# One decoder layer on eight cores: first norm's centring on two engines, gate products between the index scores, a turn in another bank, eight products on constants

## The chip, the cores and the metric

The kernel runs on the 8 cores of one Trainium2 chip. The cores don't talk to each other: each computes the whole first half of the layer for all 512 tokens (in its own order of tokens), and from the mixers on only its own 64 tokens. The metric is the device time of one execution in microseconds (us), that of the slowest core; lower is better. Names of engines: PE is TensorE, DVE VectorE, ACT ScalarE, POOL GpSimd, SP the engine that issues the DMAs.

## The reference

A layer of width 1024 for 512 tokens, all in float32:

```python
mod = c_act @ w_ada[l] + b_ada[l]
f1 = swiglu(modulate(x, sh1, sc1), ffn1_w_in[l], ffn1_w_out[l])
x = layer_norm(ALPHA * x + 0.5 * g1[:, None, :] * f1, ln1_g[l], ln1_b[l])
h = modulate(x, sh2, sc2) @ w_mix_in[l]
qa, kv_lat, qi, ki, wi, qb, kv6, gb, gm = jnp.split(h, split_points, axis=-1)
ya = dsa_mixer(qa, kv_lat, qi, ki, wi, kv_norm_g[l], w_kv_up[l], pos)
yb = nsa_mixer(qb, kv6, gb, ..., pos)
gate_a, gate_b = jnp.split(jax.nn.sigmoid(gm), 2, axis=-1)
merged = gate_a * (ya @ w_br_a[l]) + gate_b * (yb @ w_br_b[l])
mix = merged @ w_mix_out[l]
x = layer_norm(ALPHA * x + g2[:, None, :] * mix, ln2_g[l], ln2_b[l])
f2 = swiglu(modulate(x, sh3, sc3), ffn2_w_in[l], ffn2_w_out[l])
x = layer_norm(ALPHA * x + 0.5 * g3[:, None, :] * f2, ln3_g[l], ln3_b[l])
```

`layer_norm` is `(x - mean) * rsqrt(var + 1e-5) * g + b`. The first mixer scores keys with an indexer, `score = sum_h wi_h * relu(qi_h . ki)` over 4 heads, keeps the 128 best keys of each token and attends over these. The second mixer attends over compressed keys (31 blocks), over selected blocks and over a window, and adds the three with gates.

## The kernel before

One program, written engine by engine: each engine's instructions stand in the order of the code, and semaphores are all that ties the engines together. A matmul operand of full float32 precision is made of two parts of a shorter type, `hi` (a copy by ACT) and `lo` (the difference, by DVE or POOL), and a full product is three matmuls: hi.hi, hi.lo, lo.hi (`unit`). Products that need only the core's own 64 tokens (`own_unit`, `own_pair`) are plain float32 products on the loaded tile.

The weights come as a stream of 192 units of 512 KB in the order of `NAMES`. SP issues one DMA for each, in this order, into slots (`raw`, later also `raw_hidden`, `raw_xa`, `raw_inputs` and others, which become free as the stages end). A unit's DMA waits until the unit that had its slot before is consumed. The four `raw_xa` slots are first filled with the gate units `("gm",1,0,0)` to `("gm",1,1,1)`, and their second use is the three `w1` units and the first of the next gate pair; that second fill begins when PE has consumed `("gm",1,0,0)`.

The places of the change:

- **First norm.** PE sums x and x squared over the 1024 rows with a matrix of 1/1024 (L601, L605) into bank 6 (mean) and bank 7. ACT copies the mean to `tmp[2]`, DVE makes 1/std in `tmp[3]`. POOL subtracts the mean from the eight chunks of `xa` (L453), DVE multiplies each by 1/std (L1347), ACT scales and shifts it into `tmp_u` (L932) and copies it to `u_hi`, DVE makes `u_lo` (L1249). PE then multiplies chunk after chunk with two units at once, kv "small" and "lat" (L616 to L618), and with `u_lo` of chunk 0 this can start. `ahead(...)` between the multiplies makes the `lo` part of the unit two further on (L1200).
- **Index scores.** After the kw unit PE makes the scores of 4 heads (L658) into banks 0 and 1 in turn. ACT takes relu of each (L1048), DVE adds them up in `acc` (L1419, L1422) and then finds the 128 largest in 16 rounds (L1393, L1394). The third head waits for relu of the first, the fourth for relu of the second. Behind the scores stand two gate pairs into bank 7, `gate_pair(1, 0)` and `gate_pair(1, 1)`, and then the unit vs.
- **Compressed turn.** The softmax over compressed keys is made on DVE and ACT (`cmp_s`, `cmp_p`), PE turns `cmp_p` (L797) in bank 3, ACT copies it to `cmp_t`. Bank 3 is also where the first probabilities are turned (L759), so that turn waits for the copy.
- **cmp_in.** POOL sets two tiles to zero (L458) before the compress inputs are written into them.

The code's own loop of the first norm on DVE, ahead of the functions below:

```python
for k in range(DC):
    if k == CUT_AT:
        ahead(U[("out", 2, DC - 1)])
    dve.wait_ge(centred, k + 1)
    tt(xa[:, k, :], xa[:, k, :], tmp[3][:, :], ALU.mult).then_inc(t_ready, 1)
    if k >= 2:
        input_lo(1, k - 2)
```

Of the kernel before, what the change touches and what calls it, by code (L numbers as in the profile page):

```python
# [25 lines left out]
ALU = mybir.AluOpType  # L26
# [3 lines left out]
P = 128  # L30
# [30 lines left out]
ADA_LAG = 3  # L61

CUT_AT = 3

GROUPS = [range(0, 8), range(8, 16), range(16, FC)]
STRIPS2 = [(s * W, min(W, FF - s * W)) for s in range((FF + W - 1) // W)]
# [99 lines left out]
def decoder_layer(nc, x_t, c_row, w_ada_t, vecs, consts, rope_tab, small_w, stream, out):  # L166
    ctx = ExitStack()
    with ctx:
# [122 lines left out]
        consts_ready, row_ready, c_spread, c_ready, ada_done, mod_ready = (  # L291
            sem(n) for n in ("consts_ready", "row_ready", "c_spread", "c_ready", "ada_done", "mod_ready"))

        ub_ready, uh_ready, u_ready, t_ready, centred = (sem(n) for n in ("ub_ready", "uh_ready", "u_ready", "t_ready", "centred"))

        silu_done, hmul_done, hh_done, h_ready = (sem(n) for n in ("silu_done", "hmul_done", "hh_done", "h_ready"))
        xa_ready, z_done, sq_done, added_done, sum_ready = (sem(n) for n in ("xa_ready", "z_done", "sq_done", "added_done", "sum_ready"))
# [138 lines left out]
        @block.gpsimd  # L436
        def _(pool):
            tt = nc.gpsimd.tensor_tensor
            nc.gpsimd.memset(one_row[:, :], 1.0).then_inc(row_ready, 1)
            nc.gpsimd.memset(ones_d[:, :], 1.0 / D).then_inc(consts_ready, 1)  # L440
            nc.gpsimd.memset(ones_r[:, :], 1.0 / P).then_inc(consts_ready, 1)
            nc.gpsimd.memset(warm[:, :], 1.0).then_inc(consts_ready, 1)
            nc.gpsimd.memset(eps[:, :], EPS).then_inc(consts_ready, 1)
            nc.gpsimd.memset(v_cmp[:, :, :], 0.0).then_inc(consts_ready, 1)

            pool.wait_ge(con_loaded, 32)
            nc.gpsimd.tensor_copy(ident_b[:, :], ident).then_inc(consts_ready, 1)
            nc.gpsimd.tensor_copy(two_b[:, :], two[:T, :]).then_inc(consts_ready, 1)
            nc.gpsimd.tensor_copy(causal_b[:, :], causal).then_inc(consts_ready, 1)

            pool.wait_ge(mean_ready, 1)
            for k in range(DC):
                tt(xa[:, k, :], xa[:, k, :], tmp[2][:, :], ALU.subtract).then_inc(centred, 1)  # L453


            pool.wait_ge(units_done, U[("kv", "small")])
            for t in range(2):
                nc.gpsimd.memset(cmp_in[t][:, :, :, :], 0.0).then_inc(cmp_zeroed, 1)  # L458

            def residual(p, x):  # L460

                g, b = (aff[:, 4 * p + n, :].unsqueeze(2).to_broadcast([P, DC, T]) for n in (2, 3))
                tt(res[:, :, :], x, g, ALU.mult).then_inc(res_scaled, 1)
                pool.wait_ge(res_scaled, p + 1)
                tt(res[:, :, :], res[:, :, :], b, ALU.add).then_inc(res_ready, 1)

            pool.wait_ge(t_ready, DC)
            residual(0, xa[:, :, OWN])
            pool.wait_ge(u_ready, 2 * DC)
            tt(us[:, :, :], u_hi[:, :, OWN].bitcast(F32), u_lo[:, :, OWN].bitcast(F32), ALU.add).then_inc(us_ready, 1)  # L470

            def unit_lo(u):
                pool.wait_ge(hi_ready, HI_COUNT[u])
                hi, lo = parts(u)
                tt(lo[:, :], raw[SLOT[u]][:, :], hi[:, :].bitcast(F32), ALU.subtract).then_inc(lo_ready_pool, 1)

            for n in ("kc", "vc", "vs"):
                unit_lo(U[("kv", n)])

            def compress_input(t):  # L480

                src, done = (kc, vc)[t], 8 * t
                if t == 0:
                    pool.wait_ge(key_roped, 2)
                else:
                    pool.wait_ge(kv_evac, KV_NTH["vc"])
                pool.wait_ge(cmp_zeroed, t + 1)
                for par in range(2):
                    for g in range(2):
                        rows = slice(g * HD, (g + 1) * HD)  # L490
                        x = src[rows, :].rearrange("p (i l a) -> p a l i", i=S // 16, l=8, a=2)
                        for half in range(2):
                            to = cmp_in[t][par * HD:(par + 1) * HD, half * 8:(half + 1) * 8, g, :NC]
                            pe_v = pe_tab[t][rows, par, half * 8:(half + 1) * 8].unsqueeze(2).to_broadcast([HD, 8, NC])
                            tt(to, x[:, par, :, half:half + NC], pe_v, ALU.add).then_inc(cmp_in_ready, 1)
                            done += 1
                            pool.wait_ge(cmp_in_ready, done)

            compress_input(0)
            unit_lo(U[("kv", "vw")])  # L500
            compress_input(1)
# [3 lines left out]
        def _(pe):  # L505
# [99 lines left out]
                mm(bank[6 + n][:, :], ones_d[:, :], of[:, :] if n else of, start=False, stop=True).then_inc(stats_done, 1)  # L605


            pair = [U[("kv", "small")], U[("kv", "lat")]]
            for u in pair:
                wait_lo(pe, u)  # L610
# [41 lines left out]
            for h in range(NI):  # L652
                rows = slice((h % 2) * HD, (h % 2 + 1) * HD)
                if h < 2:
                    pe.wait_ge(kv_evac, KV_NTH[("kc", "vc")[h]])
                else:
                    pe.wait_ge(relu_done, h - 1)
                mm(bank[h % 2][:T, :], q_i[rows, h // 2, :], ki2[rows, :], start=True, stop=True).then_inc(logits_done, 1)  # L658
            gate_pair(1, 0)
            gate_pair(1, 1)  # L660
            pe.wait_ge(kv_std, 1)
            kv_unit("vs")
            gate_pair(1, 2)
# [84 lines left out]
            def turns(i):  # L748
                pe.wait_ge(p_scaled, i + 1)
                if i >= 2:  # L750
                    pe.wait_ge(t_read, i - 1)
                elif i == 0:
                    pe.wait_ge(hid_ready, 1)
                    pe.wait_ge(cs_read, 1)
                else:
                    pe.wait_ge(hid_read, 3)
                for t in range(KT):
                    keys = slice(t * P, (t + 1) * P)
                    last = nc.tensor.transpose(bank[3 + i % 2][:, keys], probs[i % PROBS][:, keys], ident)  # L759
                last.then_inc(t_done, 1)  # L760

            def values(p):
# [2 lines left out]
                ps = (bank[5] if kind == "a" else bank[6])[:, half * P:(half + 1) * P]  # L765
                if p == 0:
                    pe.wait_ge(cmp_read, 5)
                if p == 4:
                    pe.wait_ge(cmp_read, 5)
                first, last_of = kind in "as", kind in "aw"  # L770
# [21 lines left out]
            for i in range(N_ITEMS + VALUE_LAG):  # L792
                if i < N_ITEMS and i % 2 == 0:
                    scores(i // 2)
                if i == 2:
                    pe.wait_ge(cs_scaled, 1)
                    nc.tensor.transpose(bank[3][:, P:2 * P], cmp_p[:, :, :].rearrange("p a i -> p (a i)"), ident).then_inc(cs_turned, 1)  # L797
                if 0 <= i - TURN_LAG < N_ITEMS:
                    turns(i - TURN_LAG)
                j = i - VALUE_LAG  # L800
# [84 lines left out]
        def _(act):  # L885
# [225 lines left out]
            for i in range(N_ITEMS + VALUE_LAG):  # L1111
# [3 lines left out]
                    exps(i)  # L1115
                if i == 2:
                    act.wait_ge(cs_turned, 1)
                    copy(cmp_t[:, :], bank[3][:, P:2 * P]).then_inc(cs_read, 1)
                if i == 8 + VALUE_LAG:
                    y_move(1)  # L1120
            y_move(0)
# [58 lines left out]
        def _(dve):  # L1180
# [159 lines left out]
            nc.vector.tensor_scalar(tmp[3][:, :], tmp[3][:, :], 0.0, EPS, ALU.max, ALU.add).then_inc(var_ready, 1)  # L1340
            dve.wait_ge(std_ready, 1)
            step(nc.vector.reciprocal(tmp[3][:, :], tmp[3][:, :]))
            for k in range(DC):
                if k == CUT_AT:
                    ahead(U[("out", 2, DC - 1)])
                dve.wait_ge(centred, k + 1)
                tt(xa[:, k, :], xa[:, k, :], tmp[3][:, :], ALU.mult).then_inc(t_ready, 1)  # L1347
                if k >= 2:
                    input_lo(1, k - 2)
            for k in range(DC - 2, DC):  # L1350
# [318 lines left out]
```

## Time and profile before

| | us |
|---|---|
| median of 3 runs | 620.55 |
| lowest, highest | 618.9, 697.91 |
| profiled execution, its own time | 616.47 |
| span of its slowest core (core 2) | 614.0 |
| spans of the eight cores | 608.2 to 614.0 |

| engine | busy, share of the span | instructions |
|---|---|---|
| PE | 571.6 us, 93% | 2731 |
| DVE | 337.1 us, 55% | 526 |
| ACT | 206.8 us, 34% | 319 |
| POOL | 42.6 us, 7% | 46 |

142.63 MB are moved by DMA, nearly all of it loads. The span is what lies between the first and the last instruction of a core; the execution's own time is 2.5 us more. All rows below are of core 2 unless they say otherwise, and their times are us from the start of the span.

### The profile page before, as it was taken

Reading aid. Unit: us, or ns where it says so; the run is one execution under the profiler, and the core shown is the slowest. Engines: PE = TensorE matmul, PEld = TensorE weight load, DVE = VectorE, ACT = ScalarE, POOL = GpSimd, SP = SyncE. Lnnn points to the kernel's source line nnn. Section 1 sums busy time; section 2 is a strip of 40 time slices with the busy share of each in tenths; the row PEclk is TensorE's granted clock in tenths of the full one; section 3 lists DMA queues with packets and bytes.
Section 4 is the critical chain, followed back from the end, with each engine's and each line's share of the span. In section 5 each row is a group of like instructions: output and inputs, shape, how many; then the busy total and the mean of one; then the engine's idle time right before and its main releaser. Section 6 shows DMA issues by size and latency. Waiting matters only on the chain.

```text
span 614.0 us, 7047 instructions; the slowest of 8 cores (608.2 to 614.0 us)
## 1 busy us (share of the span) xinstructions
PE 571.6 (93%) x2731; PEld 403.9 (66%) x2731; DVE 337.1 (55%) x526; ACT 206.8 (34%) x319; POOL 42.6 (7%) x46
## 2 busy tenths in 40 slices
PE   3998999999999999999999999389989989999995
PEld 1876788888888888888888878177535636443431
DVE  3767545655565666556657377775769574220002
ACT  3344553212232223221233234557334266241110
POOL 0000000000000000000000000644640000000000
PEclk9999999999999999999999999779979999999998
DMA  7989944855764665666577333308749999999993
GB/s 196 356 289 315 335 173 167 241 171 211 239 217 162 247 237 193 245 223 199 196 239 241 102 106 135 137 18 293 234 124 310 320 335 330 319 337 342 305 340 112
DMA packets 40069, 142.63 MB, mean 232 GB/s; under 512 B 4578, under 2 KB 4834, under 8 KB 40036
## 3 DMA queue, kind: packets, MB, share of 16 engines
q1 hardware_dynamic: 40036, 142.18, 69.6%
q8 instruction: 22, 0.36, 0.2%
q14 instruction: 11, 0.09, 0.1%
HBM read 141.90 MB, written 0.26 MB: 232 GB/s over the span
## 4 chain that ended last, share of the span: by engine, by line
PE 80%; DMA 5%; DVE 5%; ACT 2%; issue 1%; DVEq 0%; ACTq 0%
PE bank L522 19%; PE bank L524 18%; PE bank L523 18%; PE bank L545 13%; DMA raw<-stream 3%; DMA ada<-w_ada_t 2%; PE bank L688 1%; PE bank L759 1%; PE bank L777 1%; PE bank L738 1%; PE bank L616 1%; DVE xa L1347 1%; PE bank L814 1%; PE bank L617 1%; PE bank L618 1%
## 5 line engine op out<-in xcount | busy, mean ns | idle before, releaser
L1200 DVE TENSOR_TENSOR w_lo<-raw,w_hi 128x1024 fp32r<-128x1024 f32 x71 | 86.8, 1225 | 122.1 <-ACT w_hi L896 122.0
L896 ACT ACTIVATE w_hi<-raw 128x1024 fp32r<-128x1024 f32 x75 | 79.1, 1057 | 186.4 <-PE bank L524 173.5
L522 PE MATMUL bank<-u_hi,w_hi 128*128 128x512 f32 x336 | 131.4, 391 | 0.7 <-ACT tmp L952 0.7
L523 PE MATMUL bank<-u_lo,w_hi 128*128 128x512 f32 x336 | 130.8, 389 | 0.0
L524 PE MATMUL bank<-u_hi,w_lo 128*128 128x512 f32 x336 | 130.7, 389 | 0.0
L1223 DVE SCALAR_TENSOR_TENSOR ada<-ada,c_act 128x1024 f32<-128x1024 f32 x72 | 86.5, 1219 | 7.6 <-ACT c_act L943 7.0
L522 PEld LDWEIGHTS bank<-u_hi,w_hi 128*128 128x128 f32 x336 | 63.1, 188 | 17.7 <-issue 3.6
L524 PEld LDWEIGHTS bank<-u_hi,w_lo 128*128 128x128 f32 x336 | 63.1, 188 | 13.2
L523 PEld LDWEIGHTS bank<-u_lo,w_hi 128*128 128x128 f32 x336 | 63.1, 188 | 13.0
L522 PE MATMUL bank<-h_hi,w_hi 128*128 128x512 f32 x176 | 69.1, 393 | 1.2 <-DVE h_lo L1280 1.1
L523 PE MATMUL bank<-h_lo,w_hi 128*128 128x512 f32 x176 | 68.5, 389 | 0.0
L524 PE MATMUL bank<-h_hi,w_lo 128*128 128x512 f32 x176 | 68.5, 389 | 0.0
L522 PEld LDWEIGHTS bank<-h_hi,w_hi 128*128 128x128 f32 x176 | 33.0, 188 | 9.9 <-DVE h_lo L1280 2.4
L524 PEld LDWEIGHTS bank<-h_hi,w_lo 128*128 128x128 f32 x176 | 33.0, 188 | 7.0
L523 PEld LDWEIGHTS bank<-h_lo,w_hi 128*128 128x128 f32 x176 | 33.0, 188 | 6.8
L453 POOL TENSOR_TENSOR xa<-xa,tmp 128x512 f32<-128x512 f32 x8 | 11.4, 1462 | 314.9 <-ACT tmp L896 314.9
L545 PE MATMUL bank<-raw,us 128*64 128x512 f32 (+1 forms) x124 | 33.1, 584 | 0.0
L572 PE MATMUL bank<-u_hi,w_hi 128*128 128x512 f32 x64 | 18.3, 433 | 11.3 <-ACT w_hi L896 11.2
L896 ACT ACTIVATE h_hi<-tmp 128x512 fp32r<-128x512 f32 x22 | 13.9, 633 | 37.5 <-DVE tmp L1276 37.5
L576 PE MATMUL bank<-u_lo,w_hi 128*128 128x512 f32 x64 | 25.7, 401 | 0.0
L577 PE MATMUL bank<-u_hi,w_lo 128*128 128x512 f32 x64 | 25.5, 399 | 0.0
L572 PEld LDWEIGHTS bank<-u_hi,w_hi 128*128 128x128 f32 x64 | 12.6, 205 | 17.6 <-ACT w_hi L896 15.0
(265 smaller groups left out, 630.1 us busy)
## 6 DMA issues: line engine op xcount, KB each, us to landing
raw<-stream SPq DMA_DIRECT2D x127, 512.0 KB, 8.3
ada<-w_ada_t SPq DMA_DIRECT2D x72, 512.0 KB, 5.7
raw_inputs<-stream SPq DMA_DIRECT2D x20, 512.0 KB, 16.8
raw_xa<-stream SPq DMA_DIRECT2D x16, 512.0 KB, 14.0
raw_hidden<-stream SPq DMA_DIRECT2D x12, 512.0 KB, 13.9
raw_sources<-stream SPq DMA_DIRECT2D x8, 512.0 KB, 18.1
raw_tmp<-stream SPq DMA_DIRECT2D x8, 512.0 KB, 15.8
xa<-x_t SPq DMA_DIRECT2D x8, 256.0 KB, 11.3
```

The costliest lines, as they stand in the source:

```text
L453: tt(xa[:, k, :], xa[:, k, :], tmp[2][:, :], ALU.subtract).then_inc(centred, 1)
L522: mm(psum[:, :], hi[:, w], x_hi[:, k, :], start=k == 0, stop=False)
L523: mm(psum[:, :], hi[:, w], x_lo[:, k, :], start=False, stop=False)
L524: last = mm(psum[:, :], lo[:, w], x_hi[:, k, :], start=False, stop=k == count - 1)
L545: last = mm(psum[rows_of(half), :w], x[:, k, :], raw[SLOT[u]][:, j * w:(j + 1) * w], start=k == 0, stop=k == chunks - 1)
L572: mm(bank[j][:, :], hi[:, cols[j]], u_hi[:, k, :], start=k == 0, stop=False)
L576: mm(bank[j][:, :], hi[:, cols[j]], u_lo[:, k, :], start=False, stop=False)
L577: last = mm(bank[j][:, :], lo[:, cols[j]], u_hi[:, k, :], start=False, stop=k == DC - 1)
L616: mm(bank[i][:, :], hi[:, w], u_hi[:, k, :], start=k == 0, stop=False)
L896: return nc.scalar.activation(to, of, ACT.Copy, scale=scale)
L1200: tt(lo[:, :], raw[SLOT[u]][:, :], hi[:, :].bitcast(F32), ALU.subtract).then_inc(lo_ready, 1)
L1223: nc.vector.scalar_tensor_tensor(out=w, in0=w, scalar=1.0, in1=c_act[:, :], op0=ALU.mult, op1=ALU.mult, accum_out=mod[:, a:a + 1]).then_in ...
```

## The change

The first norm's centring: POOL subtracts the mean from the first four chunks only; DVE does the other four from bank 6, each one right behind the multiply of the chunk four places ahead of it. POOL's zeroing of `cmp_in` moves from behind the centring to behind `us`. Behind the sums of the norm PE makes eight plain products of `ones_d` and the causal table into bank 2, which nobody reads. The two gate pairs move between the second and the third index score. The compressed turn goes to bank 5 instead of bank 3: the first turn of probabilities then waits only until DVE has read bank 3 (`cs_max`), and the wait for the copy (`cs_read`) moves to the first values that use `cmp_t`.

```diff
+POOL_CHUNKS = 4
...
             pool.wait_ge(mean_ready, 1)
-            for k in range(DC):
+            for k in range(POOL_CHUNKS):
                 tt(xa[:, k, :], xa[:, k, :], tmp[2][:, :], ALU.subtract).then_inc(centred, 1)
-
-
-            pool.wait_ge(units_done, U[("kv", "small")])
-            for t in range(2):
-                nc.gpsimd.memset(cmp_in[t][:, :, :, :], 0.0).then_inc(cmp_zeroed, 1)
...
             tt(us[:, :, :], u_hi[:, :, OWN].bitcast(F32), u_lo[:, :, OWN].bitcast(F32), ALU.add).then_inc(us_ready, 1)
+
+            pool.wait_ge(units_done, U[("kv", "small")])
+            for t in range(2):
+                nc.gpsimd.memset(cmp_in[t][:, :, :, :], 0.0).then_inc(cmp_zeroed, 1)
...
+            for _ in range(8):
+                mm(bank[2][:, :], ones_d[:, :], causal, start=True, stop=True)
+
...
                 else:
+                    if h == 2:
+                        gate_pair(1, 0)
+                        gate_pair(1, 1)
                     pe.wait_ge(relu_done, h - 1)
                 mm(bank[h % 2][:T, :], q_i[rows, h // 2, :], ki2[rows, :], start=True, stop=True).then_inc(logits_done, 1)
-            gate_pair(1, 0)
-            gate_pair(1, 1)
...
                 elif i == 0:
                     pe.wait_ge(hid_ready, 1)
-                    pe.wait_ge(cs_read, 1)
+                    pe.wait_ge(cs_max, 1)
...
                 if p == 0:
                     pe.wait_ge(cmp_read, 5)
+                if p == 1:
+                    pe.wait_ge(cs_read, 1)
...
-                    nc.tensor.transpose(bank[3][:, P:2 * P], cmp_p[:, :, :].rearrange("p a i -> p (a i)"), ident).then_inc(cs_turned, 1)
+                    nc.tensor.transpose(bank[5][:, P:2 * P], cmp_p[:, :, :].rearrange("p a i -> p (a i)"), ident).then_inc(cs_turned, 1)
...
-                    copy(cmp_t[:, :], bank[3][:, P:2 * P]).then_inc(cs_read, 1)
+                    copy(cmp_t[:, :], bank[5][:, P:2 * P]).then_inc(cs_read, 1)
...
+            def centre(k):
+                tt(xa[:, k, :], xa[:, k, :], bank[6][:, :], ALU.subtract).then_inc(centred_here, 1)
+
             for k in range(DC):
                 if k == CUT_AT:
                     ahead(U[("out", 2, DC - 1)])
-                dve.wait_ge(centred, k + 1)
+                if k < POOL_CHUNKS:
+                    dve.wait_ge(centred, k + 1)
+                else:
+                    dve.wait_ge(centred_here, k + 1 - POOL_CHUNKS)
                 tt(xa[:, k, :], xa[:, k, :], tmp[3][:, :], ALU.mult).then_inc(t_ready, 1)
+                if k + POOL_CHUNKS < DC:
+                    centre(k + POOL_CHUNKS)
                 if k >= 2:
                     input_lo(1, k - 2)
```

DVE in the first norm, before, from the reciprocal of std to the second `u_lo`:

```order
L1342 RECIPROCAL tmp_96<-tmp_96 128x512 [waits std_ready]
L1347 TENSOR_TENSOR xa<-xa,tmp_96 128x512 [waits centred,dve_step]
L1347 TENSOR_TENSOR xa<-xa,tmp_96 128x512 [waits centred] x2
L1249 TENSOR_TENSOR u_lo<-tmp_93,u_hi 128x512 [waits uh_ready]
L1200 TENSOR_TENSOR w_lo_91<-raw_59,w_hi_88 128x1024 [waits hi_ready]
L1347 TENSOR_TENSOR xa<-xa,tmp_96 128x512 [waits centred]
L1249 TENSOR_TENSOR u_lo<-tmp_94,u_hi 128x512 [waits uh_ready]
```

The same stretch of DVE now (the lines of the multiply, of the new centring, of `u_lo` and `w_lo` are 1361, 1352, 1257 and 1208):

```order
L1350 RECIPROCAL tmp_96<-tmp_96 128x512 [waits std_ready]
L1361 TENSOR_TENSOR xa<-xa,tmp_96 128x512 [waits centred,dve_step]
L1352 TENSOR_TENSOR xa<-xa,bank 128x512
L1361 TENSOR_TENSOR xa<-xa,tmp_96 128x512 [waits centred]
L1352 TENSOR_TENSOR xa<-xa,bank 128x512
L1361 TENSOR_TENSOR xa<-xa,tmp_96 128x512 [waits centred]
L1352 TENSOR_TENSOR xa<-xa,bank 128x512
L1257 TENSOR_TENSOR u_lo<-tmp_93,u_hi 128x512 [waits uh_ready]
L1208 TENSOR_TENSOR w_lo_91<-raw_59,w_hi_88 128x1024 [waits hi_ready]
L1361 TENSOR_TENSOR xa<-xa,tmp_96 128x512 [waits centred]
L1352 TENSOR_TENSOR xa<-xa,bank 128x512
L1257 TENSOR_TENSOR u_lo<-tmp_94,u_hi 128x512 [waits uh_ready]
```

Three centrings have come in ahead of the first `u_lo`, and one ahead of the second.

PE at the index scores, before (`q_i` and `ki` are the index queries and keys, `raw_xa` and `us` the operands of the gate pairs, the last row is the first product of the unit vs):

```order
L658 MATMUL bank<-ki_121,q_i 64x512 [waits kv_evac,ki_dup,q_roped]
L658 MATMUL bank<-ki_121,q_i 64x512 [waits kv_evac]
L658 MATMUL bank<-ki_121,q_i 64x512 [waits relu_done] x2
L545 MATMUL bank<-raw_xa_64,us 64x512 [waits raw_loaded15]
L545 MATMUL bank<-raw_xa_65,us 64x512 [waits raw_loaded16]
L545 MATMUL bank<-raw_xa_64,us 64x512
L545 MATMUL bank<-raw_xa_65,us 64x512
L545 MATMUL bank<-raw_xa_66,us 64x512 [waits raw_loaded17]
L545 MATMUL bank<-raw_xa_67,us 64x512 [waits raw_loaded18]
L545 MATMUL bank<-raw_xa_66,us 64x512
L545 MATMUL bank<-raw_xa_67,us 64x512
L522 MATMUL bank<-u_hi,w_hi_89 128x512 [waits lo_ready_pool,kv_std]
```

The same place on PE now:

```order
L666 MATMUL bank<-ki_121,q_i 64x512 [waits kv_evac,ki_dup,q_roped]
L666 MATMUL bank<-ki_121,q_i 64x512 [waits kv_evac]
L547 MATMUL bank<-raw_xa_64,us 64x512 [waits raw_loaded15]
L547 MATMUL bank<-raw_xa_65,us 64x512 [waits raw_loaded16]
L547 MATMUL bank<-raw_xa_64,us 64x512
L547 MATMUL bank<-raw_xa_65,us 64x512
L547 MATMUL bank<-raw_xa_66,us 64x512 [waits raw_loaded17]
L547 MATMUL bank<-raw_xa_67,us 64x512 [waits raw_loaded18]
L547 MATMUL bank<-raw_xa_66,us 64x512
L547 MATMUL bank<-raw_xa_67,us 64x512
L666 MATMUL bank<-ki_121,q_i 64x512 [waits relu_done] x2
L524 MATMUL bank<-u_hi,w_hi_89 128x512 [waits lo_ready_pool,kv_std]
```

The eight gate products now stand ahead of the two scores that wait for relu.

## Rows read from the trace of the kernel before

**Rows 1.** The page, DMA share in 40 slices of the span

```profile
DMA  7989944855764665666577333308749999999993
```

**Rows 2.** Busy times, PE's granted clock, DMA share and GB/s, 460 to 600 us

```profile
core 2: us, PE busy (x) PEld busy (x) DVE busy (x) ACT busy (x) POOL busy (x), PEclk, DMA share, GB/s
460.00:600.00 140.00, 135.17 (x887) 65.10 (x887) 50.42 (x123) 48.53 (x106) 0.00 (x0) 1.00 1.00 326
```

**Rows 3.** Timeline of SP, cores 2, 7 and 0: start, duration, line, transfer

```profile
457.06 2.72 SPq L405 DMA_DIRECT2D raw_xa<-stream  x4
...
611.38 0.82 SPq L433 DMA_DIRECT2D out<-zsq  x2
...
452.62 2.63 SPq L405 DMA_DIRECT2D raw_xa<-stream  x4
...
605.59 0.82 SPq L433 DMA_DIRECT2D out<-zsq  x2
...
457.04 2.87 SPq L405 DMA_DIRECT2D raw_xa<-stream  x4
...
611.23 0.82 SPq L433 DMA_DIRECT2D out<-zsq  x2
```

**Rows 4.** Busy times of core 0, 500 to 504 us, columns as in rows 2

```profile
500.00:504.00 4.00, 4.00 (x17) 1.59 (x16) 1.40 (x5) 1.27 (x3) 0.00 (x0) 0.50 1.01 353
```

**Rows 5.** Waits of PE: whom for, us in total, times, longest

```profile
PE bank L616 <- DVE u_lo L1249: 12.0, 1, 12.0
...
PE bank L759 <- ACT cmp_t L896: 2.7, 1, 2.7
PE bank L658 <- ACT tmp L1048: 2.7, 1, 2.7
```

**Rows 6.** Timeline of DVE and, last, POOL in the first norm

```profile
388.98 0.69 DVE L1339 TENSOR_TENSOR tmp<-bank,tmp 128x512 f32<-128x512 f32 x1 [2.60 <-ACT tmp L991]
...
394.21 4.61 DVE L1347 TENSOR_TENSOR xa<-xa,tmp 128x512 f32<-128x512 f32 x3
...
401.56 0.68 DVE L1347 TENSOR_TENSOR xa<-xa,tmp 128x512 f32<-128x512 f32 x1
402.16 0.68 DVE L1249 TENSOR_TENSOR u_lo<-tmp,u_hi 128x512 fp32r<-128x512 f32 x1
...
406.95 0.68 DVE L1347 TENSOR_TENSOR xa<-xa,tmp 128x512 f32<-128x512 f32 x1
...
389.76 3.95 POOL L453 TENSOR_TENSOR xa<-xa,tmp 128x512 f32<-128x512 f32 x3
```

**Rows 7.** A plain product (chain of waits), and busy times around the norm's products

```profile
427.90 0.86 PE bank L641 x2
...
388.70:400.60 11.90, 0.00 (x0) 0.00 (x0) 10.86 (x8) 5.30 (x8) 11.90 (x9) 0.65 0.40 159
400.60:405.90 5.30, 5.25 (x12) 4.12 (x13) 5.10 (x8) 3.49 (x6) 1.13 (x2) 0.50 0.01 3
405.90:414.00 8.10, 8.10 (x37) 6.73 (x36) 4.32 (x6) 3.81 (x7) 4.12 (x3) 1.00 0.12 15
```

**Rows 8.** Timeline of PE and, last, ACT at the index scores

```profile
447.21 1.07 PE L658 MATMUL bank<-ki,q_i 64*64 64x512 f32 x4
450.98 2.44 PE L658 MATMUL bank<-ki,q_i 64*64 64x512 f32 x4 [2.69 <-ACT tmp L1048]
453.35 5.51 PE L545 MATMUL bank<-raw_xa,us 128*64 128x512 f32 x16
...
464.47 3.65 PE L545 MATMUL bank<-raw,us 128*64 128x512 f32 x16
...
450.33 1.07 ACT L1048 ACTIVATE tmp<-bank 64x512 f32<-64x512 f32 x2
```

**Rows 9.** Timeline of DVE, from the mask to the compressed scores

```profile
483.24 0.68 DVE L1435 TENSOR_TENSOR mask_a<-acc,con 64x512 bf16<-64x512 f32 x1
493.18 0.36 DVE L1440 TENSOR_TENSOR cmp_s<-bank,con 128x64 f32<-128x64 f32 x2 [9.25 <-PE bank L788]
```

More of the change, by code:

```diff
@@ L292, in decoder_layer @@
             sem(n) for n in ("consts_ready", "row_ready", "c_spread", "c_ready", "ada_done", "mod_ready"))
-        ub_ready, uh_ready, u_ready, t_ready, centred = (sem(n) for n in ("ub_ready", "uh_ready", "u_ready", "t_ready", "centred"))
+        ub_ready, uh_ready, u_ready, t_ready, centred, centred_here = (
+            sem(n) for n in ("ub_ready", "uh_ready", "u_ready", "t_ready", "centred", "centred_here"))
         silu_done, hmul_done, hh_done, h_ready = (sem(n) for n in ("silu_done", "hmul_done", "hh_done", "h_ready"))
```

## The prediction

> **What bounds the kernel now.** I read four views. The page's row of DMA shares comes first [rows 1]: it is at 7 to 9 in most of the last sixteen slices, and from 460 to 600 us the DMA engines are busy at share 1.00 with 326 GB/s [rows 2]. TensorE (PE) also looks full there, 135 of 140 us, so which of the two is the bound has to be found elsewhere. So what happens late on PE counts only through the moment at which the stream starts its unbroken run.
>
> That moment shows on SP's queue [rows 3]: the second use of the four raw_xa slots starts at 457.06 us, as soon as PE has consumed `("gm",1,0,0)`, and the output is issued at 611.38, 154.3 us later. Core 7 restarts at 452.62 and stores at 605.59, 153.0 later; core 0 restarts at 457.04 and stores at 611.23, 154.2 later. Core 0 does this although its PE ran at the lower clock, 0.50 of full speed (1.2 GHz), from 500 to 504 us [rows 4]. The reader is to see from this that the stream of weights is the bound from the restart on: the time after the restart is nearly a constant, that a delay of PE in the attention stage does not lengthen it, and that a restart one us earlier ends the kernel one us earlier. Before 457 the end is set by PE, which never waits for data there.
>
> The waits of PE are the third view [rows 5]: 12.0 us for the first `u_lo` of the first norm (L616), 2.7 for relu (L658), 2.7 for `cmp_t` (L759). Two of these lie before the restart, one behind it. The change touches all three.
>
> **Part 1, norm: centring shared.** VectorE (DVE) has std at 394.2 and then runs three multiplies in 4.61 us, 1.54 each; beside no POOL work the same multiply takes 0.68 and the next starts 0.60 later [rows 6]. POOL centres eight chunks, from 388.5 on, the fourth done at 393.7 (389.76 + 3.95). In the changed order POOL stops there, before the first multiply. Ahead of the first `u_lo` DVE then has three multiplies and three centrings, each centring with one operand in PSUM; the nearest row for that is L1339, 0.69 beside a working POOL. Six starts of 0.61 and 0.68 for `u_lo` itself give 394.2 + 3.7 + 0.7 = 398.6, against PE's start at 400.6 before: 2.0 earlier. Bounds: at 0.69 a piece 399.0 (1.6 earlier); if nothing of the slow multiplies went away, six at 1.54 and `u_lo` at 0.68 end at 404.1, PE 3.5 later than before. I take the first, since no POOL operation is left beside them.
>
> The Trainium skill, GPSIMD Engine Reference, section 1, says that GpSimd shares its SBUF interfaces with VectorE and gets in the way of VectorE instructions that read two tensors from SBUF. By that rule the multiplies return to 0.68 and the centrings with their PSUM operand were never exposed, which is the first of these values; the 0.69 of L1339 beside POOL [rows 6] agrees with it.
>
> The later chunks gain less, because the fourth centring lies between them: the last multiply started at 406.95 [rows 6]; now 1.9 (as the fourth one) less 0.6, so about 405.6, 1.3 earlier. The last `u_lo` follows, by about 410.
>
> **Part 2, eight products in PE's wait.** One plain product of this size took 0.86 us [rows 7], so eight last 6.9, from 388.7 to 395.5. They end 3.1 us before PE is wanted at 398.6, so they delay nothing; if they were twice as long (half clock) they would end at 402.4 and cost 1.8 against before. Their use could be the clock. Before, the granted clock was 0.65 over the wait, 0.50 (1.2 GHz) from 400.6 to 405.9, 1.00 (2.4 GHz) from there to 414.0, where the pair of units ends [rows 7]. What is left is an idle stretch of 3.1 us, and the trace has a bracket for it: after idling 2.7 us ahead of L658 PE came back at half speed on core 2, two logit products in 2.44 us against 1.07 for the two ahead [rows 8], while the idle 2.7 us ahead of L759 left core 2 at 1.00 (the mean over 460 to 600) [rows 2]. So 3.1 us may go either way, and over eight cores some will fall; the slowest core decides. The pair of units costs 6 products a chunk: at half clock 6 x 0.43 = 2.6 us (12 in 5.25), at full 1.36 (37 in 8.10, with those that overlap) [rows 7]. If the clock has fallen: first chunk to 401.2, second from 401.6 to 404.2, six more chunks at full clock, 8.2 us, end near 412.4, against 414.0 or a little more before: 1.7 earlier. If it held, DVE's last `u_lo` decides and the end is 411.7: 2.4 earlier. If it rises later than before, 0.9 earlier. I take 1.7, bounds 0.9 and 2.4.
>
> The zeroing of `cmp_in` moves on POOL behind `us`. It now stands in front of the kc difference (L475), which waited for ACT anyway; two memsets have room there, and `us` itself is no later. Nothing for that.
>
> **Part 3, gate pairs between index scores.** Before: scores 0 and 1 take 1.07 us from 447.21 on, then PE waits 2.7 us for relu, makes scores 2 and 3 in 2.44, the two gate pairs in 5.44 (partly at half speed), and `vs` starts at 458.9 (453.35 + 5.51) [rows 8]. From the end of score 1 (448.3) this is 10.6 us. After: the gate pairs need no relu and their data is there since the first use of the slots; at full clock sixteen records take 3.65 us, as the pairs at 464.47 do [rows 8], so they end at 451.9. Relu 0 and 1 are done by 451.4 (450.33 + 1.07) [rows 8], so no wait is left, and scores 2 and 3 take 1.1. `vs` starts 4.7 us after 448.3: **5.9 earlier**. On a core whose clock had not fallen there the gain is only the wait and little more, 2.7 to 3.3. The slowest cores are those that fell (core 2: 614.0), so 5.9 with 3.3 as lower bound.
>
> Who is queued behind: score 3 ends at 453.0 instead of 453.4, so relu, `acc` and the 16 rounds of the top-k on DVE do not move. DVE has finished the mask at 483.9 (483.24 + 0.68) and idles 9.25 us for the compressed scores [rows 9]; with PE 5.9 earlier against DVE's chain, 3.4 of this are left. That is the cover of this part.
>
> For the stream: `("gm",1,0,0)` is consumed at 450.1 instead of about 457, so SP restarts 6.9 earlier; but the next refill waits for gate pair (1,2), which follows `vs` and so moves by 5.9. Five units of 512 KB at 326 GB/s last 8 us, the refill comes about 10 us behind the restart, so the one us between 6.9 and 5.9 becomes a gap of the DMA. Worth: 5.9.
>
> **Part 4, compressed turn in bank 5.** PE's first turn no longer waits for ACT's copy of `cmp_t`. That is up to 2.7 us on PE [rows 5], behind the restart, where core 0's slow PE cost nothing [rows 4]. Below zero I exclude it: the copy is only waited for later, by the first values. I take 0, bounds 0 and -2.7.
>
> **The sum.** 1.7 + 5.9 + 0 = 7.6 us. The profiled execution took 616.47 (span 614.0), so 608.9. The median shown is 620.55, 4.1 more; moved by the same 7.6 it is **613.0**. Own range of this case: 0.9 + 3.3 = 4.2 to 2.4 + 6.9 = 9.3 us, so 611.3 to 616.4.
>
> **Rivals.**
> - *PE counts behind the restart too.* For it: PE is busy from 460 to 600 as the DMA is, 135 of 140 us [rows 2]. Against: 154.2 us on core 0 in spite of its clock. Then 2.7 more, and with the clock held in the norm 0.7 more: 620.55 - 11.0 = 609.6. Chance 0.14; to pass 2% (608.1) every term must reach its upper bound, a third of this case.
> - *Part of it does not arrive:* the multiplies stay slow (the row's 1.54 is not POOL's doing), PE starts the norm's products 3.5 later, and the gate gain alone is left: 5.9 - 3.5 = 2.4, 618.1; or the change does not do what it says in the gate part, since other cores set the end, 3.3 + 0 = 3.3, 617.2. Against: the same multiply at 0.68 once POOL had finished. Chance 0.15, at 617.5.
> - *Slower: the stream itself gets longer.* Now the cores restart spread over 4.4 us (452.62 to 457.06) [rows 3]; with the wait gone they restart close together, and all share the memory from the first unit on. Price: 154.3 us x p. At p = 4.9% the 7.6 us are gone; at 8% the kernel takes 12.3 more, 625. Against: all eight already stream at once for 140 us at a constant 154 us. Chance 0.05.
>
> The Trainium skill, HBM Reference, section Specifications (TRN2), gives about 358 GB/s for each core of a pair. By this figure the present 326 GB/s leave the stream some room rather than being about to fall, which speaks against that last case; no sum above uses it.
>
> **How the numbers follow.** Forecast 0.66, rivals 0.14, 0.15, 0.05. The range 608.0 to 618.5 holds the forecast's own range, the second rival and most of the first; outside are the slower case and the far end of the first. A change of 2% (12.4 us) is about what a measurement of this kernel can tell from none: faster by more 0.06, within 0.90, slower by more 0.04.
>
> **What would show it.** In the changed kernel's profile: the wait at the first product of the pair, from the end of the eight products, near 3.1 us; multiplies at 0.68; `vs` about 4.7 us behind score 1 and no wait for relu on PE; SP's restart some 8 to 9 us earlier with about 155 us to the output; DVE's wait for the compressed scores near 3.4 us. It is wrong if the time from restart to output changes by more than 2 us, or if DVE's wait vanishes and the top-k chain has become the bound.

## The result, and the profile after

| | before | changed |
|---|---|---|
| median | 619.75 us (4 runs) | 613.2 us (4 runs) |
| ratio to before | 1 | 0.9895, 95% interval 0.9859 to 0.9931 |
| profiled execution, its own time | 616.47 us | 611.8 us |
| span of the slowest core | 614.0 us | 609.8 us (core 4) |
| spans of the eight cores | 608.2 to 614.0 | 604.3 to 609.8 |

The ratio is 6.5 us of 619.75, with its interval 4.3 to 8.7. Repeated beside other kernels the changed kernel gave 0.9888 (0.9871 to 0.9906) of before. It is faster, by half of what would be a clear change at 2%. In some executions the cores of one die show a lower clock and take longer: they count in the medians and are left out of the ratios, but for a few that are only about 1% longer (three of ten in turn_only; its other seven have a median of 615.6 us against 615.8 of before).

The waits of PE in the changed kernel, core 4, answer to [rows 5]:

```profile
PE bank L621 <- DVE u_lo L1257: 4.2, 2, 3.1
...
PE bank L765 <- DVE tmp L1486: 1.1, 1, 1.1
```

The wait for the first `u_lo` is 3.1 us and a second one has come, the wait for relu is gone from the list, and the first turn of probabilities waits 1.1 us for DVE's scaling of the probabilities instead of 2.7 for ACT's `cmp_t`.

The first norm on DVE, and the four centrings of POOL, core 4 (answers to [rows 6]; L1361 is the multiply, L1352 the new centring, L1257 `u_lo`):

```profile
394.54 0.69 DVE L1361 TENSOR_TENSOR xa<-xa,tmp 128x512 f32<-128x512 f32 x1
395.14 0.68 DVE L1352 TENSOR_TENSOR xa<-xa,bank 128x512 f32<-128x512 f32 x1
...
398.14 0.68 DVE L1257 TENSOR_TENSOR u_lo<-tmp,u_hi 128x512 fp32r<-128x512 f32 x1
...
405.60 0.68 DVE L1361 TENSOR_TENSOR xa<-xa,tmp 128x512 f32<-128x512 f32 x1
...
388.86 5.19 POOL L455 TENSOR_TENSOR xa<-xa,tmp 128x512 f32<-128x512 f32 x4 [316.86 <-ACT tmp L904]
```

POOL has finished at 394.05, before the first multiply, and every multiply takes 0.68 to 0.69 us. PE at the same place, with the granted clock of core 4 and, below, of core 2 (columns as in [rows 2]):

```profile
388.84 7.03 PE L611 MATMUL bank<-con,ones_d 128*128 128x512 f32 x16
398.97 0.47 PE L621 MATMUL bank<-u_hi,w_hi 128*128 128x512 f32 x1 [3.10 <-DVE u_lo L1257]
...
400.19 0.50 PE L623 MATMUL bank<-u_hi,w_lo 128*128 128x512 f32 x1
401.82 0.80 PE L621 MATMUL bank<-u_hi,w_hi 128*128 128x512 f32 x1 [1.12 <-DVE u_lo L1257]
...
397.20:401.80 4.60, 1.72 (x6) 1.05 (x6) 4.60 (x8) 3.02 (x6) 0.00 (x0) 0.84 0.00 0
401.80:407.00 5.20, 5.18 (x12) 4.13 (x13) 4.82 (x8) 4.59 (x8) 0.64 (x1) 0.50 0.00 0
```

```profile
401.80:407.00 5.20, 4.78 (x21) 3.61 (x20) 4.81 (x7) 4.53 (x8) 2.27 (x2) 1.00 0.00 0
```

After 3.10 us of idling core 4 began the first chunk at 2.4 GHz (0.47 us for its first product, 0.39 for those behind it). Its clock fell in the last product of this chunk (0.50 us instead of 0.39), before the next wait, of 1.12 us, began, and stayed at 1.2 GHz (0.50) until about 407. On core 1 it fell earlier in the chunk, in its third product, and again before the second wait:

```profile
398.51 0.47 PE L621 MATMUL bank<-u_hi,w_hi 128*128 128x512 f32 x1 [3.10 <-DVE u_lo L1257]
...
399.05 0.53 PE L623 MATMUL bank<-u_hi,w_lo 128*128 128x512 f32 x1
399.38 0.63 PE L621 MATMUL bank<-u_hi,w_hi 128*128 128x512 f32 x1
```

Core 2 never lost it. Core 3 came out of the same 3.10 us at 1.2 GHz:

```profile
400.43 0.77 PE L621 MATMUL bank<-u_hi,w_hi 128*128 128x512 f32 x1 [3.10 <-DVE u_lo L1257]
...
400.40:402.00 1.60, 1.57 (x4) 1.31 (x5) 1.60 (x3) 0.08 (x1) 0.00 (x0) 0.50 0.00 0
402.00:404.00 2.00, 2.00 (x7) 1.16 (x6) 2.00 (x5) 1.47 (x3) 0.00 (x0) 0.66 0.00 0
404.00:406.00 2.00, 2.00 (x11) 1.58 (x10) 1.80 (x4) 2.00 (x4) 0.00 (x0) 1.00 0.00 0
```

but it was back at 2.4 GHz before 404 (2.9 us behind the start of the pair), and its pair took 13.3 us like that of core 2 (14.9 to 15.0 on cores 0 and 4).

At the index scores (core 4, answers to [rows 8]):

```profile
447.06 1.07 PE L666 MATMUL bank<-ki,q_i 64*64 64x512 f32 x4
448.06 3.65 PE L547 MATMUL bank<-raw_xa,us 128*64 128x512 f32 x16
451.65 1.07 PE L666 MATMUL bank<-ki,q_i 64*64 64x512 f32 x4
```

From score 0 to the end of score 3 there is no idle time, the gate pairs are as quick as those elsewhere, and score 3 ends 4.6 us behind score 1. The queue of SP on core 4, and DVE's wait for the compressed scores on that core (answers to [rows 3] and [rows 9]):

```profile
450.03 2.68 SPq L407 DMA_DIRECT2D raw_xa<-stream  x4
...
607.23 0.82 SPq L435 DMA_DIRECT2D out<-zsq  x2
```

```profile
DVE cmp_s L1456 <- PE bank L796: 2.8, 1, 2.8
```

On the eight cores the second fill of raw_xa begins at 446.7 to 450.0 us instead of 452.6 to 457.1, and DVE still waits 2.8 to 4.2 us for PE.

To compare kernels without the scatter between cores I cut each core's time at four points that its timelines show: the start of the last sum of the first norm (387.66 on core 2 before), the end of the pair of units (414.09), the second fill of raw_xa (457.06), and the output (611.38). Mean of the eight cores, with the lowest and highest:

| kernel | sums to end of pair | end of pair to second fill | second fill to output |
|---|---|---|---|
| before | 26.1 (25.5 to 26.9) | 42.2 (40.3 to 43.0) | 154.4 (153.0 to 155.6) |
| changed | 24.7 (24.3 to 26.0) | 36.1 on all | 156.4 (155.0 to 158.3) |
| changed, again | 24.7 (24.3 to 26.0) | 36.1 on all | 155.1 (153.9 to 156.3) |
| gate_only | 26.2 (25.5 to 26.6) | 36.1 on all | 155.3 (154.5 to 157.3) |
| norm_only | 24.3 (24.3 to 24.4) | 41.5 (40.3 to 42.0) | 154.2 (153.5 to 155.8) |
| turn_only | 26.0 (25.3 to 26.8) | 41.6 (40.3 to 43.0) | 153.7 (152.3 to 155.1) |
| products_only | 26.1 (25.3 to 26.8) | 41.9 (40.3 to 43.0) | 154.1 (153.0 to 154.9) |
| no_products | 24.7 (24.4 to 25.0) | 36.1 on all | 155.4 (154.1 to 157.5) |
| products_11 | 24.4 (24.3 to 24.4) | 36.1 on all | 155.7 (153.9 to 157.2) |
| products_11, again | 24.3 (24.3 to 24.4) | 36.1 on all | 155.5 (154.7 to 156.8) |
| delay_late | 24.7 (24.3 to 25.8) | 36.1 on all | 155.1 (154.2 to 156.6) |
| delay_early | 24.6 (24.3 to 25.9) | 39.7 on all | 155.1 (154.5 to 156.3) |
| gates_first | 24.4 (24.3 to 24.4) | 36.1 on all | 155.2 (153.6 to 157.5) |
| pool_5 | 23.7 on all | 36.1 on all | 155.1 (154.3 to 156.5) |

The mean of the changed kernel, again, adds up to 216.0 us, that of before to 222.7: 6.8 us less, as in the ratio.

### The profile page after: what moved, and what is told of

The parts are those of the page before. It is cut to its first block, busy times and chain, and to the rows that moved or that the text cites. A ratio compares the mean times of both kernels' runs of the same rounds, so it can differ in the third digit from the quotient of the medians.

```text
span 609.8 us, 7080 instructions; the slowest of 8 cores (604.3 to 609.8 us)
## 1 busy us (share of the span) xinstructions
PE 577.6 (95%) x2747; PEld 406.3 (67%) x2747; DVE 334.6 (55%) x530; ACT 206.7 (34%) x319; POOL 36.0 (6%) x42
## 4 chain that ended last, share of the span: by engine, by line
PE 80%; DVE 5%; DMA 3%; ACT 2%; issue 2%; DVEq 0%; ACTq 0%
PE bank L524 19%; PE bank L525 18%; PE bank L526 18%; PE bank L547 14%; DMA raw<-stream 3%; PE bank L694 1%; PE bank L785 1%; PE bank L765 1%; PE bank L822 1%; PE bank L621 1%; PE bank L558 1%; ACT w_hi L904 1%; PE bank L622 1%; PE bank L623 1%; PE bank L744 1%
## 5 line engine op out<-in xcount | busy, mean ns | idle before, releaser
L526 PEld LDWEIGHTS bank<-u_hi,w_lo 128*128 128x128 f32 x336 | 63.1, 188 | 13.1
L455 POOL TENSOR_TENSOR xa<-xa,tmp 128x512 f32<-128x512 f32 x4 | 5.2, 1322 | 316.9 <-ACT tmp L904 316.9
```

The lines of the kernel that those rows point to most:

```text
L526: last = mm(psum[:, :], lo[:, w], x_hi[:, k, :], start=False, stop=k == count - 1)
```

## The experiments

The ratios are to the kernel before, of runs on the same chip.

**The four parts, each alone in the kernel before.** `gate_only` has this edit and nothing else:

```diff
                 else:
+                    if h == 2:
+                        gate_pair(1, 0)
+                        gate_pair(1, 1)
                     pe.wait_ge(relu_done, h - 1)
...
-            gate_pair(1, 0)
-            gate_pair(1, 1)
```

> The kernel before with only the two gate pairs moved between the second and third index score. Theory A (the stream of weights is the bound from SP's second fill of raw_xa on, and the part is worth its shift of PE): the fill starts about 7 us earlier and the kernel is 5.9 us faster, ratio about 0.9905; PE has no wait for relu there. Theory B (the stream gets longer as the cores restart closer together): the fill still starts 7 us earlier, but the time from it to the output grows by more than the 1 us that the first refill costs, and only 3 to 4.5 us arrive.

Measured: 0.9907 (0.9864 to 0.9949), 5.7 us of 616. The way to the second fill is 36.1 us on every core, 6.9 less than on the cores that had been slowest, and from the fill to the output it is 0.9 longer in the mean. Theory A holds in both terms; the change carries nearly all of its gain here. SP's queue in this kernel, core 2:

```profile
448.95 2.52 SPq L405 DMA_DIRECT2D raw_xa<-stream  x4
...
606.24 0.82 SPq L433 DMA_DIRECT2D out<-zsq  x2
```

`norm_only` has the shared centring and POOL's later zeroing:

```diff
-            for k in range(DC):
+            for k in range(POOL_CHUNKS):
                 tt(xa[:, k, :], xa[:, k, :], tmp[2][:, :], ALU.subtract).then_inc(centred, 1)
...
                 tt(xa[:, k, :], xa[:, k, :], tmp[3][:, :], ALU.mult).then_inc(t_ready, 1)
+                if k + POOL_CHUNKS < DC:
+                    centre(k + POOL_CHUNKS)
```

> The kernel before with only the centring shared by POOL and DVE and the zeroing of cmp_in moved on POOL. Theory A: the first u_lo is ready about 1.9 us earlier, but PE then works at 1.2 GHz until DVE is no longer the limit, and 1.3 to 1.7 us of it arrive: ratio 0.9975. Rival: the multiplies get no faster, because their 1.54 us had nothing to do with POOL; then PE starts 3.5 us later and the kernel is about 3 us slower.

Measured: 0.9963 (0.9917 to 1.0008), 2.3 us, with 1.000 at the edge of the interval. The trace is clearer than the time of the whole: sums to end of pair is 24.3 instead of 26.1, 1.8 less, on all eight cores. The rival (multiplies no faster) is out.

`turn_only`:

```diff
-                    nc.tensor.transpose(bank[3][:, P:2 * P], cmp_p[:, :, :].rearrange("p a i -> p (a i)"), ident).then_inc(cs_turned, 1)
+                    nc.tensor.transpose(bank[5][:, P:2 * P], cmp_p[:, :, :].rearrange("p a i -> p (a i)"), ident).then_inc(cs_turned, 1)
...
-                    pe.wait_ge(cs_read, 1)
+                    pe.wait_ge(cs_max, 1)
...
+                if p == 1:
+                    pe.wait_ge(cs_read, 1)
```

> The kernel before with only the compressed turn in bank 5. Theory A (the stream is the bound there): PE's 2.7 us wait for cmp_t goes or shrinks to 1 us, and the time does not change, ratio 1.000 within 0.002. Theory C (PE counts behind the restart too): 1.6 to 2.7 us faster, ratio 0.996 to 0.9975.

Measured: 1.0029 (0.999 to 1.0067). PE's wait is 1.1 us instead of 2.7, here in the waits of core 6:

```profile
PE bank L759 <- DVE tmp L1472: 1.1, 1, 1.1
```

and nothing of the 1.6 us arrives in the ratio. Theory C is out: its 0.9975 lies outside the interval. The time from fill to output in the one trace, 153.7 against 154.4, can't tell, as it is 154.1 and 154.2 in the two other kernels whose order behind the scores is that of before.

`products_only`:

```diff
+            for _ in range(8):
+                mm(bank[2][:, :], ones_d[:, :], causal, start=True, stop=True)
```

> The kernel before with only the eight plain products on constants in PE's wait of the first norm. They end 5.1 us before the first u_lo. Theory A: the granted clock falls in those 5.1 us as it does now in 12, and nothing changes: ratio 1.000. Rival: the clock is still at 2.4 GHz when the pair of units begins, and up to 2.5 us are gained there, ratio 0.996.

Measured: 1.0005 (0.9949 to 1.006). This interval alone doesn't exclude the rival's 0.996; the trace does: on all eight cores the clock fell within the 5.1 us, the first product of the pair takes 0.76 to 0.77 us, and the pair takes as long as before (13.1 against 13.2 us in the mean).

**How many products.** `after_again` is the changed kernel unedited, as the standard:

> The changed kernel again, as the standard for the other runs of this call. Ratio to before 0.988 to 0.991.

Measured: 0.9888 (0.9871 to 0.9906). `no_products` takes the loop out:

```diff
-            for _ in range(8):
-                mm(bank[2][:, :], ones_d[:, :], causal, start=True, stop=True)
```

> The changed kernel without the eight products. Theory A: PE idles 10 us ahead of the pair of units, the clock is at 1.2 GHz for all of its first 5 us on every core, and the pair ends about 0.7 us later than with them on a core that came back at 2.4 GHz, the same on one that did not; the kernel is 0 to 1 us slower than the changed kernel. Rival: the products are most of the norm's gain, and without them 2 us or more are lost.

Measured: 0.9907 (0.9878 to 0.9935), which does not differ from the standard. PE came back at 1.2 GHz, here core 2:

```profile
398.43 0.77 PE L618 MATMUL bank<-u_hi,w_hi 128*128 128x512 f32 x1 [9.97 <-DVE u_lo L1254]
```

yet sums to end of pair is 24.7, the same mean as with eight products. (norm_only has the same norm and no products either, and took 24.3 on all eight cores: there the clock was back within 4.5 us of the start of the pair, here on seven cores only after 5.3 to 6.0.) `products_11`:

```diff
-            for _ in range(8):
+            for _ in range(11):
```

> The changed kernel with eleven products instead of eight: they end 0.5 us before the first u_lo instead of 3.1. Theory A: the granted clock stays at 2.4 GHz on all cores through the pair of units, DVE becomes its limit, the pair ends 1.0 to 1.6 us earlier than with eight and the kernel gains as much. Rival: the idle 1.1 us between the first chunks lets the clock fall all the same, and nothing is gained.

Measured: 0.9889 (0.9874 to 0.9904), and 0.988 (0.9861 to 0.99) when it was run again:

> The kernel with eleven products again, as the standard for gates_first and pool_5. Ratio 0.989.

The wait is 0.53 us (core 3):

```profile
388.17 9.60 PE L611 MATMUL bank<-con,ones_d 128*128 128x512 f32 x22
398.30 0.47 PE L621 MATMUL bank<-u_hi,w_hi 128*128 128x512 f32 x1 [0.53 <-DVE u_lo L1257]
```

and the clock held on all eight cores: the pair ends after 24.4 us on the mean, at most 24.4. Theory A was right on the clock and wrong on its worth: 0.4 us in the mean and 1.6 on the two cores that had lost it for long, not 1.0 to 1.6 on all, and the whole kernel does not show it. With the clock held the pair takes 13.3 to 13.4 us on all cores, of which PE's own work is eight chunks of 1.36, 10.9 us: the rest is waiting for DVE.

**Does PE count behind the second fill?** `delay_late` puts four plain products on PE in the hidden units of the last part:

```diff
+                if s == 2:
+                    for _ in range(4):
+                        mm(bank[6][:, :], ones_d[:, :], causal, start=True, stop=True)
```

> The changed kernel with four more plain products (3.4 us) on PE ahead of the third strip of the last layer's hidden units, behind SP's second fill of raw_xa; their result is read by nobody. Theory A (the stream is the bound there): no change, within 0.5 us. Theory C (PE counts there): 2.5 to 3.4 us slower than the changed kernel.

`delay_early` puts the same four ahead of the fill:

```diff
                     if h == 2:
+                        for _ in range(4):
+                            mm(bank[7][:, :], ones_d[:, :], causal, start=True, stop=True)
                         gate_pair(1, 0)
```

> The changed kernel with four more plain products (3.4 us) on PE between the second index score and the moved gate pairs, ahead of SP's second fill of raw_xa; the gate pairs overwrite their result. Theory A (PE's way to the second fill is what counts): from the end of the first pair of units to the fill 39.5 us instead of 36.1, and the kernel 3.4 us slower than the changed one, ratio to before 0.994. Rival (the stream makes it good, as some of its 24 us behind the fill are idle): 1 us or less is lost, ratio 0.990.

Measured: late 0.9883 (0.9866 to 0.99) against 0.9888 without, so 3.4 us of PE cost nothing; early 0.9952 (0.9936 to 0.9969), 0.64% or 3.9 us more than the standard. The rows of both on PE, the late one on core 1 and the early one on core 7, and SP's queue on that core 7:

```profile
547.07 3.70 PE L878 MATMUL bank<-con,ones_d 128*128 128x512 f32 x8
```

```profile
446.92 3.70 PE L664 MATMUL bank<-con,ones_d 128*128 128x512 f32 x8
...
452.51 2.69 SPq L407 DMA_DIRECT2D raw_xa<-stream  x4
...
608.76 0.82 SPq L435 DMA_DIRECT2D out<-zsq  x2
```

The same four products take the same 3.7 us in the trace. Early, the way to the fill grows from 36.1 to 39.7 and the time behind it does not shrink; late, neither changes. Where the late delay goes is seen on core 2, in the last turn of a hidden strip, first in the changed kernel, then in delay_late:

```profile
574.61 0.44 PE L558 MATMUL bank<-con,strip 128*128 128x128 f32 x2
```

```profile
580.59 0.44 PE L558 MATMUL bank<-con,strip 128*128 128x128 f32 x2
```

Behind the fill these are 127.9 and 131.7 us, while the output comes at 155.0 and 155.3: PE still is 3.8 us late at the last stage of products and makes it good there, where the changed kernel waits for loads. This is the shown core of the case: up to the second fill PE sets the time, from then on the stream does. The cover is small, though: in the changed kernel PE has a wait for the stream near the end on all eight cores (0.8 to 2.7 us listed), in delay_late on one (0.4). A longer delay was not tried.

**Two attempts at a faster kernel,** both with eleven products. `gates_first` also moves the gate pairs (1,2) and (1,3) ahead of the unit vs, in `NAMES` and on PE, and on ACT the sigmoid of these gates ahead of the copy of vs (not shown):

```diff
-    names += [("kv", "kw")] + [("gm", 1, i, s) for i in range(2) for s in range(2)]
-    names += [("kv", "vs")] + [("gm", m, i, s) for m, i in ((1, 2), (1, 3), (0, 0), (0, 1)) for s in range(2)]
+    names += [("kv", "kw")] + [("gm", 1, i, s) for i in range(4) for s in range(2)]
+    names += [("kv", "vs")] + [("gm", 0, i, s) for i in range(2) for s in range(2)]
...
-            kv_unit("vs")
             gate_pair(1, 2)
             gate_pair(1, 3)
+            pe.wait_ge(kv_std, 1)
+            kv_unit("vs")
```

> With eleven products, and the gate pairs (1,2) and (1,3) too ahead of the unit vs, in the stream as on PE. It frees the slots of the next refill 5 us earlier, where the DMA engines stand at share 0.5 to 0.6 eight to twelve us behind the fill. Theory A: the time from the fill to the output goes from about 155.3 back to 154.5, so 0.5 to 1 us faster than products_11, ratio 0.988. Rival: the gap only moves behind vs and nothing is gained, or ACT waits for the later vs unit and delays the kc copy.

Measured: 0.9871 (0.9853 to 0.9889), the lowest ratio of all, but products_11 beside it gave 0.988 (0.9861 to 0.99), and the intervals overlap. The DMA share behind the fill, in three stretches of 8, 4 and 8 us, first products_11 (the second run, core 2), then gates_first (core 3):

```profile
447.51:455.51 8.00, 8.00 (x36) 4.91 (x32) 7.38 (x11) 2.39 (x5) 1.76 (x2) 1.00 0.86 226
455.51:459.51 4.00, 4.00 (x19) 1.18 (x18) 3.83 (x8) 2.34 (x6) 0.00 (x0) 1.00 0.67 225
459.51:467.51 8.00, 8.00 (x40) 4.54 (x41) 7.62 (x18) 4.54 (x9) 0.00 (x0) 1.00 0.92 302
```

```profile
449.76:457.76 8.00, 8.00 (x36) 3.02 (x33) 7.35 (x12) 4.27 (x7) 0.53 (x1) 1.00 0.87 259
457.76:461.76 4.00, 4.00 (x20) 3.27 (x19) 3.83 (x9) 0.00 (x0) 0.00 (x0) 1.00 1.01 263
461.76:469.76 8.00, 8.00 (x40) 4.53 (x39) 7.62 (x17) 4.93 (x13) 0.00 (x0) 1.00 0.77 272
```

The gap at 0.67 is filled and another opens behind vs, at 0.77; over the 20 us the share is 0.86 instead of 0.85 on these two cores. In the mean of the eight cores 6.75 MB arrive in the first 24 us instead of 6.38, worth 1.1 us of stream, but the fill-to-output time shrank by 0.3 only. In this trace the stream ran at 327 GB/s between 24 and 130 us behind the fill, against 330 in products_11, which over 106 us is about the missing 0.8; why it ran slower is open.

`pool_5` gives POOL five chunks:

```diff
-POOL_CHUNKS = 4
+POOL_CHUNKS = 5
```

> With eleven products, and POOL centres five chunks instead of four, so that its fifth centring runs beside DVE's first multiply. Theory A: this multiply takes 1.2 us again instead of 0.68, one centring of 0.61 less is left on DVE ahead of the last u_lo; both cancel, the pair of units ends within 0.3 us of products_11, ratio 0.989.

Only two of its six executions can be compared (607.6 and 608.5 us), too few for a ratio. Its trace says that the expectation missed: sums to end of pair is 23.7 us, 0.7 less than with four. The fifth centring does slow the first multiply,

```profile
393.95 1.27 DVE L1361 TENSOR_TENSOR xa<-xa,tmp 128x512 f32<-128x512 f32 x1
395.15 0.68 DVE L1352 TENSOR_TENSOR xa<-xa,bank 128x512 f32<-128x512 f32 x1
```

by 0.6, which makes the first chunk later, but it takes a centring out of the row between the later chunks, and those decide when DVE is the limit of the pair.

## Why the prediction was right

**The sum** was 7.6 us, as 613.0; the median is 613.2 and the ratio says 6.5 (4.3 to 8.7). That the median was met to 0.2 us is in part luck: the sum is 1.1 too large against this ratio, 0.7 against the repeat's (0.9888 of 619.75 is 6.9). In the one profiled execution the slowest core gained only 4.2 us, because cores 0, 4 and 7 had a longer end of the stream (below) and cores 0 and 4 were the two that lost the clock for longest.

**What bounds the kernel:** shown. The two delays of equal length, early and late, test what the trace of before could only suggest. That trace suggests it once more in the chain of work that ended last (core 2), where a load is the piece that all else waits for near the end:

```profile
585.85 1.55 PE bank L545 x7
587.40 17.31 DMA raw<-stream
```

**Part 1, norm.** The working gave PE's start 2.0 us earlier; from the start of PE's last sum it is 11.0 us instead of 13.0, 2.0 earlier. The last multiply, worked out as 1.3 earlier, is 1.7 earlier (17.6 us behind that sum instead of 19.3). POOL as the reason of the slow multiplies is shown twice: they are at 0.68 without it, and in pool_5 the one that runs beside POOL is at 1.27 again. The Trainium skill's rule, GPSIMD Engine Reference, section 1, agrees with both, and with the new centring of one PSUM operand at 0.68; no run here had the centring itself beside a working POOL, and the nearest row is L1339 of before, at 0.69.

**Part 2, products.** This is the term that was mis-sized in its cases. The working said: clock fallen, 1.7 us; clock held, 2.4. Against the 26.4 us of core 2 before, six cores now take 24.3 to 24.4, 2.1 less: three that kept the clock and three whose clock was back 2.9 to 4.1 us behind the start of the pair, which cost nothing because DVE was the limit. Cores 0 and 4 take 25.9 to 26.0 and gained 0.5 only, less than the lower bound of 0.9. The working asked only whether the clock falls within the wait of 3.1 us. On these two it fell behind the wait, 1.2 and 1.4 us into the first chunk, and it was back only 8.0 to 8.2 us behind the start of the pair. The repeat shows the same on cores 4 and 5 (26.0 and 25.8). The 1.7 that was predicted for a fallen clock is what no_products shows (24.7 against 26.4 on core 2 before). So no gain of the products is shown: against no_products they help six cores by 0.4 and hurt two by 1.2, against norm_only (24.3) they help none, and DVE is the limit where the clock holds.

**Part 3, gate pairs.** 6.9 us earlier to the fill was predicted, 6.9 measured (43.0 to 36.1); 1 us to be given back as a gap of the stream, 0.9 measured in gate_only. `vs` was to start 4.7 us behind score 1, and score 3, which it follows, ends 4.6 us behind it. That the slowest cores are those whose clock fell in the wait is in the trace of before: the four with 43.0 us (0, 2, 3 and 5) made scores 2 and 3 at 1.2 GHz, in 2.44 to 2.45 us, and three of them have the longest spans. With the wait gone all eight cores take 36.1. DVE's cover was to shrink from 9.25 to 3.4 us; it is 2.8 to 4.2.

**Part 4, compressed turn.** 0, shown by turn_only, with the wait down by 1.6 as the trace can tell.

**The rivals.** That PE counts behind the fill is out by turn_only and delay_late. That the multiplies stay slow is out by norm_only. The longer stream appeared in small: 156.4 us in the profiled execution, 2.1 more than before, 1.4% where the rival needed 4.9%. One us of this is the predicted gap. The rest was not there in the repeat (155.1) nor in gate_only (155.3), so it goes with the execution and not with the change; its stream ran at 327 GB/s between 24 and 130 us behind the fill, that of the repeat at 330.

## What to carry to other kernels

Before costing an edit, find the last point at which the stream of loads had to wait for compute, and measure from it to the end on several cores: if this is constant while the engines differ, only edits ahead of that point count, and they count one to one; how much work behind it stays free has to be tried. A wait of one engine is worth more than its length if the clock falls in it or right behind it: here a wait of 2.7 us cost 5.9 on the slowest cores, and independent work put into it returned all of that. Filler work without a use returns nothing if another engine sets the pace once the clock is up.

## What the runs showed of the hardware

**The clock can fall after a wait has ended, while PE works.** In the changed kernel's profiled execution cores 3 and 6 lost it in the wait of 3.10 us; cores 1, 0 and 4 lost it 0.7, 1.2 and 1.4 us behind its end, in the products of the first chunk and before the next wait began; cores 2, 5 and 7 kept it. With eleven products, through waits of 0.53 and 1.2 us, all eight kept it. The wait of 2.7 us ahead of the third score did the same in the kernel before: cores 0, 2, 3 and 5 lost the clock in the wait (43.0 us from end of pair to fill), cores 1, 4 and 7 right behind the scores, in the gate products (41.7 to 42.0), and only core 6 kept it (40.3). The rows of cores 1 and 6:

```profile
449.31 1.55 PE L658 MATMUL bank<-ki,q_i 64*64 64x512 f32 x4 [2.69 <-ACT tmp L1048]
450.80 5.35 PE L545 MATMUL bank<-raw_xa,us 128*64 128x512 f32 x16
```

```profile
450.55 1.55 PE L658 MATMUL bank<-ki,q_i 64*64 64x512 f32 x4 [2.70 <-ACT tmp L1048]
452.03 3.65 PE L545 MATMUL bank<-raw_xa,us 128*64 128x512 f32 x16
```

So a first product at full speed behind a wait does not show that the wait cost no clock: the products of the next microseconds have to be read too.

**The end of the stream is ragged.** On core 7 of the changed kernel, 158.3 us from fill to output, the DMA share goes down over some 4 us, and in the last 2 of them stands near 0.09, which would be one or two engines of sixteen (an estimate from the share); on core 2, 155.0 us, that stretch is under 1 us. First core 7, then core 2:

```profile
594.00:596.00 2.00, 1.49 (x6) 0.47 (x6) 0.00 (x0) 0.00 (x0) 0.00 (x0) 1.00 0.88 340
596.00:598.00 2.00, 1.70 (x6) 0.39 (x6) 0.00 (x0) 0.00 (x0) 0.00 (x0) 1.00 0.26 107
598.00:600.00 2.00, 2.00 (x8) 0.47 (x4) 0.00 (x0) 0.00 (x0) 0.00 (x0) 1.00 0.09 35
600.00:602.00 2.00, 1.92 (x7) 0.47 (x6) 0.00 (x0) 0.00 (x0) 0.00 (x0) 1.00 0.00 0
```

```profile
592.00:594.00 2.00, 1.93 (x8) 0.57 (x8) 0.00 (x0) 0.00 (x0) 0.00 (x0) 1.00 0.81 297
594.00:596.00 2.00, 1.89 (x8) 0.43 (x8) 0.00 (x0) 0.00 (x0) 0.00 (x0) 1.00 0.06 23
```

PE must wait for the last piece of the last unit, so such a remainder goes into the time of the slowest core. The loads end 3 us later behind the fill on core 7 than on core 2 (151.1 and 148.1 us), about as much as the outputs lie apart (3.3 us); why it is longer on some cores was not tried.
